# Sums of token halves moved ahead of the up product's wait in the plain pairs of a two-layer backbone

**Profiler page.** One profiled execution on the slowest core, in us unless ns is written; L12 is line 12 of the kernel. 1 busy time (PEld: TensorE's weight loads), 2 busy tenths in 40 slices (PEclk: granted clock), 3 DMA queues, 4 the chain that ended last, 5 costly groups with the idle time before them and its releaser, 6 DMA issues.

```text
span 2783.1 us, 40131 instructions
## 1 busy us (share of the span) xinstructions
PE 2675.1 (96%) x15624; PEld 2512.6 (90%) x15624; DVE 2056.2 (74%) x3184; ACT 1176.3 (42%) x1860; POOL 390.2 (14%) x312
## 2 busy tenths in 40 slices
PE   5999999999988999999999999999999989999999
PEld 5999999998976899999999999999997775788898
DVE  7887878774558587878777877787878667666674
ACT  3233333346447644332323523242436866533342
POOL 3111111110012521111111211100022410211000
PEclk8999999999999999999999999999999999999999
DMA  9888989621120047889897589874522110378453
GB/s 347 209 228 248 274 252 267 169 67 54 59 62 1 1 143 203 245 224 281 229 274 212 137 221 258 248 214 131 165 69 83 61 46 1 114 201 235 145 165 125
DMA packets 161691, 464.13 MB, mean 167 GB/s; under 512 B 13281, under 2 KB 14433, under 8 KB 160609
## 3 DMA queue, kind: packets, MB, share of 16 engines
q1 hardware_dynamic: 87200, 247.65, 26.3%
q0 software_dynamic: 56448, 146.81, 24.3%
q10 hardware_dynamic: 17856, 67.12, 6.8%
HBM read 459.43 MB, written 148.90 MB: 219 GB/s over the span
## 4 chain that ended last, share of the span: by engine, by line
PE 78%; DVE 11%; DMA 5%; ACT 3%; issue 3%; POOL 0%; ACTq 0%; SPq 0%; DVEq 0%; POOLq 0%
PE banks L698 11%; PE banks L702 11%; PE banks L700 11%; PE banks L786 9%; PE banks L788 9%; PE banks L787 9%; DMA raw<-sums 4%; PE banks L705 3%; PE banks L709 3%; PE banks L707 3%; DVE banks L2019 1%; DVE tmp L2292 1%; PE banks L1233 1%; DVE wl L2086 1%; DVE wl L2014 1%
## 5 line engine op out<-in xcount | busy, mean ns | idle before, releaser
L1362 ACT ACTIVATE wh<-raw 128x1024 fp32r<-128x1024 f32 (+2 forms) x194 | 181.8, 937 | 611.8 <-PE banks L702 458.7
L2019 DVE SCALAR_TENSOR_TENSOR banks<-mraw,scb 128x1024 f32<-128x1024 f32 x240 | 304.9, 1270 | 11.6 <-DMA mraw<-in_wmn 7.9
L2014 DVE TENSOR_TENSOR wl<-raw,wh 128x1024 fp32r<-128x1024 f32 (+2 forms) x216 | 234.3, 1085 | 95.5 <-ACT wh L1362 93.2
L1427 ACT ACTIVATE wh<-raw 128x512 fp32r<-128x512 f32 (+1 forms) x210 | 161.6, 774 | 326.6 <-DMA raw<-sums 156.7
L698 PE MATMUL banks<-hh,wh 128*128 128x384 f32 x1056 | 270.4, 337 | 9.3 <-DVE wl L2014 9.0
L786 PE MATMUL banks<-xh,wh 128*128 128x384 f32 (+1 forms) x796 | 258.0, 324 | 12.8 <-DVE wl L2086 12.7
L702 PE MATMUL banks<-hh,wl 128*128 128x384 f32 x1056 | 269.9, 336 | 0.0
L700 PE MATMUL banks<-hl,wh 128*128 128x384 f32 x1056 | 269.7, 336 | 0.0
L788 PE MATMUL banks<-xh,wl 128*128 128x384 f32 (+1 forms) x796 | 256.6, 322 | 0.0
L787 PE MATMUL banks<-xl,wh 128*128 128x384 f32 (+1 forms) x796 | 256.5, 322 | 0.0
L698 PE MATMUL banks<-xh,wh 128*128 128x384 f32 x880 | 230.7, 343 | 21.4 <-DVE xl L2284 12.0
(11 more groups left out here) (427 smaller groups left out, 6225.5 us busy)
## 6 DMA issues: line engine op xcount, KB each, us to landing
raw<-sums SPq DMA_DIRECT2D x140, 512.0 KB, 6.0
sums<-in_w POOLq DMA_DIRECT2D x88, 768.0 KB, 8.5
mraw<-in_wmn ACTq DMA_DIRECT2D x120, 512.0 KB, 5.7
a<-in_w SPq DMA_DIRECT2D x70, 512.0 KB, 4.3
sums<-in_w POOLq DMA_DIRECT2D x22, 1536.0 KB, 8.8
sums<-sums POOLq DMA_DIRECT2D x44, 768.0 KB, 9.6
raw<-in_w SPq DMA_DIRECT2D x80, 384.0 KB, 4.3
raw<-in_w SPq DMA_DIRECT2D x52, 512.0 KB, 3.9
```

The source lines that it names most:

```text
L1362: act.activation(wh[slot][:, 0:nk * P], raw[slot][:, 0:nk * P], ACT.Copy).then_inc(hi_done, 1)
L1427: act.activation(W_HI[slot_of(name, last)], W_SRC[name], ACT.Copy).then_inc(w_hi, 1)
L2014: dve.tensor_tensor(wl[slot][:, 0:nk * P], raw[slot][:, 0:nk * P], wh[slot][:, 0:nk * P].bitcast(F32), ALU.subtract).then_inc(lo_done, 1)
L2019: return dve.scalar_tensor_tensor(B67[:], tile, 1.0, scv[:, s, :], ALU.mult, ALU.mult, accum_out=out)
```

**Starting point.**

- time, median of 3 runs (range): 2786.47 us (2783.3 to 2787.67)
- the profiled execution: time, span: 2784.83 us, 2783.1 us
- PE busy: 2675.1 us, 96%
- DVE busy: 2056.2 us, 74%
- ACT busy: 1176.3 us, 42%
- DMA, mean: 167 GB/s
- chain that ended last: PE 78%, DVE 11%, DMA 5%, ACT 3%, issue 3%
- PE's wait for `wl` of L2014 ahead of L698, whole span: 18.5 us in 11 times, the longest 3.3 us
- from the end of one gate or up product to the next, `ffn(1)`: 8.32 us
- from the end of one of that group's down products to the next: 4.16 us

**Computes.**

```python
def swiglu(h, w1, w3, w2):
    return (jax.nn.silu(h @ w1) * (h @ w3)) @ w2

def _half_ffn(h, g, m, k, w1, w3, w2):
    y = swiglu(_modulate(h, g, m, k), w1, w3, w2)      # _modulate: RMS norm, scale and shift by m
    return h + (0.5 * m[:, :, 3 * k + 2] * y).astype(h.dtype)
# ...
m = (sc @ w_mod[i] + b_mod[i]).reshape(Bsz, 1, N_MOD, D_MODEL)   # the modulation
```

**Patch.** DVE makes `sums` ahead of the modulation dots of the same pair, and `sums_lo` behind the dots, both ahead of its wait for the pair's up product; before, both came behind the pair's hidden chunk. ACT rounds the sums (`sum_hi`) between the rounding of the next gate's weights and the wait for its own gate's Silu; before, it did so last in the pair.

```diff
@@ ACT
             def plain_pair(f, ch, i, t, nk, ns):
                 bh = hidden_bufs(f)[0]
                 split_hi(t + 2, 0, t // 2 + 1, nk)
+                if ch >= 2:
+                    sum_hi(f, ch - 2)
                 act.wait_ge(mm_done, t + 1)
@@ ACT
                         next_mods(f, ("up", ch))
-                        if ch >= 2:
-                            sum_hi(f, ch - 2)
@@ DVE
                         def ahead():
                             if f == 0 and ch < 2:
                                 gate_dots(2 * ch)
+                            if ch >= 2:
+                                sums(f, ch - 2)
                             if f < 3:
                                 dot_mods(f, ("up", ch))
+                            if ch >= 2:
+                                sums_lo(f, ch - 2)
 
                         def behind():
                             if f == 0 and ch < 2:
                                 gate_dots(2 * ch + 1)
-                            if ch >= 2:
-                                sums(f, ch - 2)
-                                sums_lo(f, ch - 2)
```

**Forecast.** PE was taken to bound each block's first group, with DVE and ACT needing to stay ahead. About +2.4 us in `ffn(0)`, +0.3 in `ffn(1)` and `ffn(2)` together, +3.8 in `ffn(3)`: 6.5 us slower, 2793 us, range 2787.5 to 2797.5.

**After the run.** Change in run time: +0.36%.

The changed kernel takes 2796.68 us (median of 17 runs, 2788.71 to 2809.95), the kernel before 2786.47 us in as many runs (2780.50 to 2790.54). The ratio is 1.0036, with a 95% interval of 1.0028 to 1.0045: the change costs 10 us, between 7.8 and 12.5.

A forecast was written before the change was run, and what follows sets the result against it.

The forecast's parts named there:

- The old wait: PE's wait ahead of the third down product: 3.30 us in `ffn(1)`, near 2.9 in `ffn(0)` and `ffn(2)`, about 0.8 in `ffn(3)`; all removed.
- a wait of the first down product for the last hidden chunk: In `ffn(0)` to `ffn(2)`, chunk 3's hidden chunk comes late and PE's first down product waits about 3.2 us.
- over 12: DVE's work, with the rounding ahead, from gate product's end to product of gate and up: over 12 us, against 8.3.
- The late Silu in `ffn(3)`: ACT's Silu stands behind the sums; the next gate waits about 1.1 us for its bank, four times: 4.5 us.
- the same wait for the Silu: In `ffn(0)`, where gate dots delay chunk 2, the gate's wait for its bank is about 2 us.

**Why the prediction was right in direction, and which terms it mis-sized.**

The main cause of the loss: sums of token halves were moved ahead of things that PE needs sooner. ACT's Silu, which frees the gate's bank, now stands behind DVE's sums; and DVE's product of gate and up, from which the first down product's last hidden chunk is made, stands behind sums, dots and the sums' rest. Putting only the rounding back behind the Silu brought the time from 10 us above the kernel before to 2.0 us above it (-2.0 to +5.9). The old stall, which the change does remove, had about the same size as the one that replaces it (2.9 to 3.3 us against 3.3).

Point by point:

- The old wait would go. The prediction took 2.9, 3.30 and 2.9 us ahead of the third down product of `ffn(0)` to `ffn(2)` and 0.8 in `ffn(3)` as gains. All four are gone from the trace after. Right.
- It would come back as a wait of the first down product for the last hidden chunk, about 3.2 us in three blocks. Measured: 3.35, 3.27 and 3.27 us. That the cause is DVE's work and not ACT's order was shown by cutting the four dots of that pair to 8 columns: the 3.3 us fell to 0.7 us or less in each block, and the kernel took 5.6 us less than before the change. With DVE's order left as changed and only ACT's rounding put back behind the Silu, the three waits stayed at 3.3 us. Right. (From the gate product's end to the multiplication DVE took 11.8 us, where "over 12" had been added up.)
- The late Silu in `ffn(3)` would cost about 1.1 us four times. Measured: 1.40 us three times and 0.87, in sum 5.1 us instead of 4.5. The mechanism held; with the change made in `ffn(3)` alone the kernel was 0.20% slower (0.04 to 0.35%).
- In `ffn(0)` the same wait for the Silu was put at 2 us. This term was mis-sized: it measured 0.49 us. In the trace after, PE reaches this place 2.8 us later than in the trace before and DVE only 1.3 us later, and both differences are there before the first moved instruction, so 1.5 us of the forecast were the start of one execution. With the change in `ffn(0)` to `ffn(2)` alone it was 0.5 us again.
- Missed altogether: a wait of 0.85 to 0.87 us ahead of the seventh down product in three blocks, 2.6 us in sum. In the trace, DVE makes the fourth sums there, ACT rounds them ahead of that product's weights (1142.73 and 1143.81 us in `ffn(1)`), and the weights' rest comes at 1144.45, when PE is already free. Before, the third down product of `ffn(1)`, at the lower clock behind the old stall, took 5.84 us instead of 4.16 while DVE made the third sums, and the fourth sums began 2.0 us after the start of the fifth product; now they begin 2.9 us after it. This reading is from the traces; no run took that rounding out of the way.
- Sum: 6.5 us were forecast, 8.2 us are in the waits, and 10 us (7.8 to 12.5) were measured. By block, the forecast was +2.4 us in `ffn(0)`, +0.3 in `ffn(1)` and `ffn(2)` together and +3.8 in `ffn(3)`; timed between the same matmuls of both traces, with the clock in it, it was +3.5, +1.7 and +4.2. The time of 2796.68 us lies in the stated range, near its upper end: the 2.6 us were not in the sum, and the 1.5 us too much for the Silu in `ffn(0)` made up for part of them, which was luck.

The likeliest wrong reading of such a change is to count only the hole that it fills: 1.24 us of DVE waiting for ACT, and 10 us of PE waiting for weights. The 1.24 us are indeed hidden behind the dots, and DVE's busy share is lower than before. But from the gate product's end it now takes DVE 11.8 us to come to the multiplication, where the up product takes 8.3 us, and moving the sums from behind the multiplication to ahead of it only chose which of DVE's results comes late.

What stays open: the exact split of the 10 us. In the one trace it is 5.2 us in `ffn(0)` to `ffn(2)` and 4.2 in `ffn(3)`; by the times, the change in `ffn(0)` to `ffn(2)` alone gave 7.8 us with an interval of 2.5 to 13.4, and the two halves measured alone add up to 13.4 us where the whole is 10.0.

**What to carry to other kernels.**

Before work is moved into an engine's idle time ahead of a wait, sum up what then stands between the event that starts it and the result that the bounding engine needs next, and compare it with the length of one of that engine's products: here 11.8 us against 8.3. Keep an operation that frees a PSUM bank from standing behind a wait for another engine where PE needs the bank soon; here, with the rounding moved behind the Silu, 8 of the 10 lost us came back, without any other change. Where an engine is short of time in one pair, look for work that can leave that pair: here its order within the pair only moved the stall, and cutting four dots short removed it.

**What the runs showed that was not expected.**

A stall of PE of about 3 us can cost more than its length. In five of the six such stalls of the two main traces the granted clock falls behind it, from 1.00 ahead of it to 0.93 or 0.86 as the mean of the 25 us around it, against 1.00 where the stalls were shorter than 0.9 us. In `ffn(0)` after, the second down product then took 5.95 us (DVE's updates of x, which wait for the ends of the first and the second, start at 140.31 and 146.26 us), where in `ffn(1)`, at a clock of 1.00, it took 4.08 (1123.30 and 1127.38). In sum this was about 5 us of the kernel before, and in the trace of the kernel whose dots of chunk 3 were cut to 8 columns, where the stalls are gone, it is gone too. The four Silu stalls of 0.87 to 1.40 us in `ffn(3)` did not have this price: the granted clock from 2450 to 2510 us was 1.00. But they, too, cost more than the waits say: from the start of chunk 2's gate product to that of the second down product PE lost 6.2 us against the trace before, where the four waits add up to 5.1.
